# A two-block transformer kernel: three reorderings on ScalarE, TensorE and VectorE

**Profile.** The page is one execution under the profiler, slowest core; times in us unless marked ns, Lnnn a source line. Parts: engine busy times, 40 slices in busy tenths (PEclk is TensorE's granted clock), DMA queues, the critical chain, the costliest instruction groups (busy, mean ns, idle before and its releaser), DMA issues.

```text
span 1840.3 us, 24911 instructions
## 1 busy us (share of the span) xinstructions
PE 1770.3 (96%) x8482; PEld 1458.0 (79%) x8482; DVE 1063.0 (58%) x1492; ACT 798.6 (43%) x1144; POOL 242.6 (13%) x312
## 2 busy tenths in 40 slices
PE   6889999999999999989999999999999999999997
PEld 4668888887888888868888888878888778888885
DVE  4677777776346666459755657685546343323333
ACT  4366666665422322265323534744433365215421
POOL 0011111110002110122111226121110200000001
PEclk8999999999999999999999999999999999999999
DMA  9153333333436653326565663111121322333331
GB/s 314 43 146 112 105 113 112 112 110 95 168 118 193 199 187 115 104 96 208 173 196 169 194 201 105 35 59 46 35 69 58 92 80 91 103 93 93 101 102 57
DMA packets 70512, 220.84 MB, mean 120 GB/s; under 512 B 8993, under 2 KB 17313, under 8 KB 70433
## 3 DMA queue, kind: packets, MB, share of 16 engines
q1 hardware_dynamic: 51664, 160.73, 27.9%
q0 software_dynamic: 17632, 56.83, 10.0%
q10 hardware_dynamic: 1136, 2.23, 0.3%
HBM read 217.52 MB, written 2.23 MB: 119 GB/s over the span
## 4 chain that ended last, share of the span: by engine, by line
PE 91%; DVE 4%; ACT 2%; DVEq 1%; DMA 1%; issue 1%; ACTq 0%; SPq 0%
PE bank L394 23%; PE bank L396 23%; PE bank L395 23%; PE bank L1037 2%; PE bank L1039 2%; PE bank L1038 2%; PE bank L425 1%; PE bank L426 1%; PE bank L1088 1%; PE bank L427 1%; PE bank L1089 1%; PE bank L1090 1%; PE bank L615 1%; PE bank L619 1%; PE bank L1312 1%; PE bank L1308 1%
## 5 line engine op out<-in xcount | busy, mean ns | idle before, releaser
L369 ACT ACTIVATE whi<-wraw 128x1024 fp32r<-128x1024 f32 x280 | 295.7, 1058 | 431.0 <-PE bank L396 345.5
L394 PE MATMUL bank<-uhi,whi 128*128 128x512 f32 x1212 | 479.1, 395 | 2.1 <-DVE wlo L380 2.1
L396 PE MATMUL bank<-uhi,wlo 128*128 128x512 f32 x1212 | 472.0, 389 | 0.0
L395 PE MATMUL bank<-ulo,whi 128*128 128x512 f32 x1212 | 471.6, 389 | 0.0
L380 DVE TENSOR_TENSOR wlo<-wraw,whi 128x1024 fp32r<-128x1024 f32 x280 | 351.5, 1256 | 202.7 <-ACT whi L369 182.2
L394 PEld LDWEIGHTS bank<-uhi,whi 128*128 128x128 f32 x1212 | 227.8, 188 | 50.2 <-DVE wlo L380 2.6
L396 PEld LDWEIGHTS bank<-uhi,wlo 128*128 128x128 f32 x1212 | 227.5, 188 | 48.0
L395 PEld LDWEIGHTS bank<-ulo,whi 128*128 128x128 f32 x1212 | 227.8, 188 | 47.7 <-issue 1.7
L394 PE MATMUL bank<-vhi,whi 128*128 128x512 f32 x664 | 259.1, 390 | 0.0
L396 PE MATMUL bank<-vhi,wlo 128*128 128x512 f32 x664 | 258.4, 389 | 0.0
L395 PE MATMUL bank<-vlo,whi 128*128 128x512 f32 x664 | 258.3, 389 | 0.0
(11 more groups left out here) (362 smaller groups left out, 2276.8 us busy)
## 6 DMA issues: line engine op xcount, KB each, us to landing
wraw<-in_units SPq DMA_DIRECT2D x280, 512.0 KB, 3.6
aring<-in_ada POOLq DMA_DIRECT2D x160, 256.0 KB, 3.7
slab<-in_ada SPq DMA_DIRECT2D x32, 256.0 KB, 7.0
es<-decay_rows POOLq DMA_DIRECT2D x32, 256.0 KB, 4.5
eac<-decay_rows POOLq DMA_DIRECT2D x32, 128.0 KB, 3.0
x<-in_xT SPq DMA_DIRECT2D x2, 1024.0 KB, 8.6
xr<-in_xT ACTq DMA_DIRECT2D x1, 2048.0 KB, 13.0
outT<-xr SPq DMA_DIRECT2D x8, 256.0 KB, 2.1
```

The costliest lines, as they stand in the source:

```text
L369: act.activation(whi[:, at % SLOTS, :], wraw[:, at % RAW, :], ACT.Copy).then_inc(w_hi, 1)
L394: pe.matmul(out, wh, rhs_hi(k), start=first and k == 0, stop=False)
L395: pe.matmul(out, wh, rhs_lo(k), start=False, stop=False)
L396: mm = pe.matmul(out, wl, rhs_hi(k), start=False, stop=last and k == KT - 1)
```

**Timings so far.**

- median of 3 runs: 1841.98 us (1840.3 to 1844.66)
- profiled execution, its own time: 1841.98 us
- span of its trace: 1840.3 us
- TensorE (PE) busy: 1770.3 us, 96%
- VectorE (DVE) busy: 1063.0 us, 58%
- ScalarE (ACT) busy: 798.6 us, 43%
- GpSimd (POOL) busy: 242.6 us, 13%
- chain that ended last: PE 91%, DVE 4%, ACT 2%

**Task.**

```python
# state-space branch, after the scan over chunks
y = y + d_skip[:, None] * xs
y = y.reshape(bsz, seqlen, D_SSM) * silu(z)
yg = y.reshape(bsz, seqlen, SSM_GROUPS, D_SSM // SSM_GROUPS)
yg = yg * rsqrt(mean(yg * yg, axis=-1, keepdims=True) + EPS)
...
# one chunk of gated linear attention
b = cumsum(gb, axis=2)
q_dec = qb * exp(b)
att = where(tri, einsum('bhtd,bhsd->bhts', q_dec, kb * exp(-b)), 0.0)
o = einsum('bhts,bhsv->bhtv', att, vb) + einsum('bhtd,bhdv->bhtv', q_dec, s)
s_new = exp(b_last)[..., None] * s + einsum('bhsd,bhsv->bhdv', kb * exp(b_last - b), vb)
```

**Change tried.** On ScalarE the Square of a group's output moves in slots of groups 1 to 7 from slot 4 (behind the convolution) to slot 5, behind the Silu of the gate. In GLA's start the first turn of the keys moves ahead of the last product of values, on TensorE and on ScalarE, and half of the latent key products of head 1 moves from the start into period 0. In the periods VectorE splits one unit ahead of the first mask and another ahead of the second, and starts the first log sums ahead of the third mask.

```diff
@@ act_slot
-            if prev and n == (4 if here else 5):
-                act.wait_ge(S["f_y"], g)
-                act.activation(sqs[:], ys[:, 1 - par_, :, :], ACT.Square).then_inc(S["f_sq"], 1)
             if here and n == 2:
...
             if here and n == 5:
                 wait_unit(act, ph, 0, n)
                 act.wait_ge(S["f_y"], g)
                 act_gate(act, 4, PH[ph]["banks"][n])
+            if prev and n == 5:
+                act.wait_ge(S["f_y"], g)
+                act.activation(sqs[:], ys[:, 1 - par_, :, :], ACT.Square).then_inc(S["f_sq"], 1)
@@ gla_start_pe
             values_pe(pe, 0, 4)
+            keys_turned_pe(pe, 0, 0)
             values_pe(pe, 0, 5)
-            keys_turned_pe(pe, 0, 0)
-            keys_lat_pe(pe, 1, 0, 4)
             keys_turned_pe(pe, 0, 1)
@@ gla_period_pe
             scores_pe(pe, h, 0)
-            middle = 6 if h == 0 else 4
             gate_pe(pe, n, 0)
-            keys_lat_pe(pe, n, middle - 2 if h == 0 else 0, middle)
+            keys_lat_pe(pe, n, 0, 4)
             scores_pe(pe, h, 1)
             states_pe(pe, h, 0)
             gate_pe(pe, n, 1)
-            keys_lat_pe(pe, n, middle, KT)
+            keys_lat_pe(pe, n, 4, KT)
@@ gla_start_act
             decay_act(act, 0, 1)
+            keys_turned_act(act, 0, 0)
             values_act(act, 0, 2)
-            keys_turned_act(act, 0, 0)
             keys_turned_act(act, 0, 1)
@@ gla_period_dve
+            lo_part(dve, GLA0 + 4 * h + 6, 0)
             att_dve(dve, h, 0)
-            lo_part(dve, GLA0 + 4 * h + 6, 0)
+            lo_part(dve, GLA0 + 4 * h + 7, 0)
             att_dve(dve, h, 1)
             states_dve(dve, h, 0)
+            logs_dve(dve, n, 0)
             att_dve(dve, h, 2)
-            logs_dve(dve, n, 0)
             states_dve(dve, h, 1)
             att_dve(dve, h, 3)
             decay_queries_dve(dve, h)
-            lo_part(dve, GLA0 + 4 * h + 7, 0)
             logs_dve(dve, n, 1)
             lo_part(dve, GLA0 + 4 * h + 8, 0)
             states_dve(dve, h, 2)
```

**Estimate beforehand.** TensorE sets the pace in the SSM and GLA stages, with the chain of waits on it for 91% of the span. Sum: 1842 + 20.5 - 3 = 1859.5 us, between 1851 and 1867; slower 0.94.

**Outcome.** Run time went up by 1.0%.

The changed kernel took 1861.15 us (median of 4 runs, 1860.14 to 1864.95) beside 1842.35 us before (4 runs): a ratio of 1.0105, 95% interval 1.0087 to 1.0125. The forecast was 1859.5 us, between 1851 and 1867, and slower: the measured time lies in that range, 1.7 us above the forecast. The profiled execution took 1862.17 us, its span is 1860.5 us.

What follows compares the result with a forecast made beforehand.

Steps and rivals of the forecast that it cites:

- The main cause: SSM groups 1 to 7: Square behind the gate's Silu leaves TensorE standing at the sum matmul, seven slots, 20.5 us.
- The size of one wait: At the sum matmul: Square 1.06, GpSimd 1.45, some 0.3 us handing over; TensorE stands still about 2.9 us.
- the clock should hold: The granted clock stays at 1.00, as around a stand of 2.8 us; no added time in the sum.
- The GLA term: GLA's reordering of the same work gives back 1 us of TensorE's waits per period, 3 us in all.
- The start of GLA: Second key turn still waits; 2.75 us of key products moved behind it hide in period 0's wait: about zero.

**Why the prediction was right, and which two terms were off.**

**The main cause, as forecast.** Moving the Square behind the gate makes TensorE stand still for 2.65 us in each of seven groups, 18.6 us in all, because its queue holds the sum matmul at the old place and nothing behind it starts. With this move alone the kernel took 1867.74 us beside 1843.34 us (ratio 1.0131, 1.0115 to 1.0146). With the sum matmul taken one weight unit later, and all else as changed, the wait is gone and the kernel took 1834.4 us, less than before the change. Behind the late sum of group 7, at 453.32 us, the next unit's first matmul starts at 453.88 us, though it does not read the sum. The Trainium skill, "TensorE: Matmul & The Clock Gate", Part 2, Step-by-step, says that matmuls stay in program order and only weight loads are pulled ahead; the trace agrees on the matmuls, and at this wait the next unit's weight load too came only at 453.86 us.

**The size of one wait** was forecast at 2.9 us and measured 2.65 us. Most of the difference is GpSimd's addition of the squares: the prediction took it at 1.45 us from its old place, and at the new one it took 1.26 us.

**The step that failed: "the clock should hold".** The prediction put the clock's cost at nothing, from one window around one stand of 2.8 us in GLA, in which the granted clock was 1.00. Behind the two other stands of that length in the same trace it was 0.72 on the mean of six microseconds; the prediction does not weigh them. After the change it fell behind four of the seven new waits, in groups 2, 4, 5 and 6, to a mean of 0.74, 0.72, 0.72 and 0.76 over the six microseconds from the sum matmul on; behind the other three it was 1.00. By estimate, six microseconds at 0.74 do the work of 6 x 0.74 = 4.4 us; over the four groups that loses (0.26 + 0.28 + 0.28 + 0.24) x 6 = 6.4 us. With the 18.6 us of waiting it makes 25.0 us. In the traces the stretch from where the first sum was due to the start of the eighth grew from 325.53 us (141.67 to 467.20) to 350.96 us (144.26 to 495.22), by 25.4 us. When the waits were filled with 77 matmuls that add nothing to the output, the clock stayed at 1.00 behind all seven and the loss of the whole change fell from 18.8 to 12.2 us: the excess over the waits was the clock. So the Square's move was forecast to cost 20.5 us, and alone it cost 24.4 us.

**The GLA term** was forecast at -3 us and measured -6.6 us: with the new order of GLA alone the kernel took 1836.72 us beside 1843.34 us (ratio 0.9959, 0.9944 to 0.9974). The waits fell by 3.8 us, near the forecast of 3 us in sum: TensorE waited 12.7 us in GLA before (8.4 and 2.1 for states and decayed queries, 0.9 and 0.8 for masks, 0.5 for others) and 8.9 us after, mostly 5.8 us for masks and 2.8 us for turned keys. They did not fall where forecast: instead of 1 us in each of the three scanning periods, the second and the third gave 2.0 us each, and the first together with the start of GLA nothing (4.3 us before, 4.5 us after). Most of the rest of the gain goes with the clock: two of the three state waits before were followed by a spell at a mean of 0.72, by estimate 0.28 x 6 = 1.7 us each, and after the change no wait in GLA is longer than 1.5 us and the clock is 1.00 in every period. The second scanning period, in which the clock was 1.00 before and after, shrank by 1.95 us with the new order alone, about what its waits lost; the third, in which it had fallen, by 3.56 us with the same fall in waits. No run held the clock up in GLA with the waits left in place, so there its share is read from the traces alone.

**The start of GLA.** That the second turn of the keys would still wait for its keys, and that the first scanning period would take up the key products moved out of the start, was forecast. The first turn's wait was not: it had none before and now waits 1.48 us, and the second 1.28 us (0.21 before), 2.8 us in all.

**Why the total fitted.** Both misses come mostly from the clock and have opposite signs: the loss of the Square's move came out 3.9 us larger than forecast, net of the shorter waits, and the gain of GLA 3.6 us larger. By this luck the sum, 1859.5 us, lay only 1.7 us under the measured 1861.15 us. Of the 20.2 us between the two traces, 2.6 us lie ahead of the first of the late sums, in code that is the same in both kernels: the first group's scan began at 105.3 us before the change and at 106.9 to 108.1 us in the five other traces. What makes this is not settled, and it is not counted to the change.

**What to carry to other kernels.**

Moving an operation later on one engine is paid on the engine whose in-order queue holds its reader: look up where the reader stands, and move it along, if only by one unit of ready work (here that turned 1861.15 us into 1834.4 us). Price a stand of a busy TensorE at more than its length where the trace shows it: look at the granted clock behind every stand of that length, not behind one. A reordering that turns a few long stands into more short ones can gain more than the waits it removes: here 6.6 us, for 3.8 us of waits.

**What was not expected of the hardware.**

Stands of 2.65 us had two prices: where the clock held, a group took 50.0 us, and where it fell 51.5 to 51.7 us, against 47.3 us without a stand. The clock fell behind the same groups, 2, 4, 5 and 6, in the traces of two different kernels (the full change and the Square's move alone); what picks them was not settled. In group 2 of the changed kernel it was 0.50 from 197 to 199 us, which is 1.2 GHz, and 1.00 again from 200 to 203 us, which is 2.4 GHz, with TensorE busy throughout. The Trainium skill, "TensorE: Matmul & The Clock Gate", Part 1, What's actually happening, says that the low level is the default and that activity releases the higher one; the traces agree: the clock came back in each spell while TensorE worked on, and with the stands filled it never fell there. Behind the stands of up to 1.5 us in GLA it stayed at 1.00.
